# adaLN computed by rows, a gate chain spread over two groups, h normalised by ScalarE, w_out scaled on GpSimd

## The edit

Four parts. (1) The head: silu(c) becomes the stationary operand and w_ada the moving one; ScalarE copies the two rows of 512 that result, four small transpositions turn them into columns. The small constants are loaded from ScalarE's queue instead of behind w_ada, and VectorE waits for them only after mod. (2) The chain of gates: the gate matmuls of the next block move to the end of a group, and the sums, totals, exponent and weights of a block into its first group, instead of the end of the one before. (3) The mixing loop: VectorE no longer centres and gates h; it forms minus mean times rstd, ScalarE normalises h with it, GpSimd multiplies by the gate; z_sum goes ahead of den, and ScalarE's rstd ahead of the second half of the transposed rows. (4) GpSimd scales the rows of w_out between its weightings of v, with two operations instead of VectorE's one.

```diff
     def sp_prog(sp):
         sp.dma_start(out=cT[:], in_=cT_d).then_inc(s_cT, 16)
         sp.dma_start(out=b_adaT[:], in_=b_ada_d).then_inc(s_cT, 16)
+        sp.dma_start(out=cst[:], in_=cst_d).then_inc(s_cst, 16)
         for blk in range(4):
             sp.dma_start(out=wa[blk], in_=w_ada_d[:, blk * 512:(blk + 1) * 512].rearrange("(k p) n -> p k n", p=128)).then_inc(s_wa[blk], 16)
-        sp.dma_start(out=cst[:], in_=cst_d).then_inc(s_cst, 16)
-        for dst, src in ((flags, flags_d), (bsT, bsT_d), (qkw, qkw_d), (qkb, qkb_d),
-                         (fcw, fcw_d), (fcb, fcb_d), (cwk, cw_d), (xe, xe_d), (ef, ef_d), (gbo, gbo_d.partition_broadcast(128)),
-                         (gbs, gb_d.rearrange("a b -> (a b)").partition_broadcast(128)),
-                         (lng, lng_d.partition_broadcast(128)), (mngT, mngT_d), (ln1c, ln1c_d)):
-            sp.dma_start(out=dst[:], in_=src).then_inc(s_consts, 16)
...
         pe.wait_ge(s_siluc, 1)
-        for blk in range(4):
-            b = blk % 2
-            pe.wait_ge(s_wa[blk], 16)
+
+        def ada_T(blk):
+
+            pe.wait_ge(s_modrow, blk + 1)
+            if blk == 0:
+                pe.wait_ge(s_cst, 16)
             if blk >= 2:
                 pe.wait_ge(s_mod, blk - 1)
             for j in range(4):
-                for k in range(8):
-                    mm = pe.matmul(PB[2 + b][:, j * 2:j * 2 + 2], lhsT=wa[blk][:, k, j * 128:(j + 1) * 128], rhs=siluc[:, k, :], start=(k == 0), stop=(k == 7))
+                mm = pe.transpose(PB[2 + blk % 2][:, j * 2:j * 2 + 2], modrow[blk % 2][0:2, j * 128:(j + 1) * 128], ident[0:2, 0:2])
             mm.then_inc(s_adat, 1)
+
+        for blk in range(4):
+            pe.wait_ge(s_wa[blk], 16)
+            if blk >= 2:
+                pe.wait_ge(s_modrow, blk - 1)
+            for k in range(8):
+                mm = pe.matmul(PB[blk % 2][0:2, :], lhsT=siluc[:, k, :], rhs=wa[blk][:, k, :], start=(k == 0), stop=(k == 7))
+            mm.then_inc(s_adaps, 1)
+            if blk:
+                ada_T(blk - 1)
+        ada_T(3)
...
         slot_gates(0)
-        slot_sums(0)
         for n in range(NG):
             sl = GROUPS[n][0]
             for h in range(4):
                 k_mm(n, h)
                 if h < GT[n]:
                     v_mm(n, h)
+                if h == 1 and n in B_FIRST:
+                    slot_sums(BLOCK_OF[n])
                 if n and 2 * h < GT[n - 1]:
                     k_T(n - 1, h)
-                if h == 1 and n in B_LAST and n < NG - 1:
+                if h == 3 and n in B_LAST and n < NG - 1:
                     slot_gates(BLOCK_OF[n] + 1)
                 if h == 1 and n == NG - 1:
                     pe.wait_ge(s_win, 256)
                     own_gates()
                 if n and h == 2:
                     state_mm(n - 1)
-            if n in B_LAST and n < NG - 1:
-                slot_sums(BLOCK_OF[n] + 1)
...
         act.activation(out=siluc[:], in_=cT[:], func=AF.Sigmoid).then_inc(s_sig, 1)
+        for dst, src in ((flags, flags_d), (bsT, bsT_d), (qkw, qkw_d), (qkb, qkb_d),
+                         (fcw, fcw_d), (fcb, fcb_d), (cwk, cw_d), (xe, xe_d), (ef, ef_d), (gbo, gbo_d.partition_broadcast(128)),
+                         (gbs, gb_d.rearrange("a b -> (a b)").partition_broadcast(128)),
+                         (lng, lng_d.partition_broadcast(128)), (mngT, mngT_d), (ln1c, ln1c_d)):
+            act.dma_start(out=dst[:], in_=src).then_inc(s_consts, 16)
+        for blk in range(4):
+            act.wait_ge(s_adaps, blk + 1)
+            if blk >= 2:
+                act.wait_ge(s_adat, blk - 1)
+            act.activation(out=modrow[blk % 2], in_=PB[blk % 2][0:2, :], func=AF.Copy).then_inc(s_modrow, 1)
...
                 k_silu(n, h)
-                if h == 2 and n in B_LAST and n < NG - 1:
-                    slot_gates(BLOCK_OF[n] + 1)
+                if h == 2 and n in B_FIRST:
+                    slot_weights(BLOCK_OF[n])
                 if h == 2 and n == NG - 1:
                     own_softplus()
             if n in B_LAST and n < NG - 1:
-                slot_weights(BLOCK_OF[n] + 1)
+                slot_gates(BLOCK_OF[n] + 1)
...
+        def h_norm(c):
+            act.wait_ge(s_hsh, c + 1)
+            for h in range(4):
+                n, t = 4 * (c % 2) + h, Hq[c % 2][:, h * 128:(h + 1) * 128]
+                ins = act.activation(out=t, in_=t, func=AF.Identity, bias=nmh[:, n:n + 1], scale=rstd[:, n:n + 1])
+            ins.then_inc(s_hn, 1)
...
         for p in range(NT + 4):
+            if 0 <= p - 1 < NT:
+                h_norm(p - 1)
             if 0 <= p - 2 < NT:
                 yT_ev(p - 2)
             if p < NT:
...
                 h2T_ev(p - 4, 0)
             if 0 <= p - 3 < NT:
                 z_norm(p - 3)
+            if p < NT:
+                h_rstd(p)
             if 0 <= p - 4 < NT:
                 h2T_ev(p - 4, 1)
-            if p < NT:
-                h_rstd(p)
...
-        slot_totals(0)
-        slot_exponent(0)
         for n in range(NG):
             sl = GROUPS[n][0]
             for h in range(4):
...
                 k_taps(n, h)
                 if n and 2 * h < GT[n - 1]:
                     k_weight(n - 1, h)
-                if h == 2 and n in B_LAST and n < NG - 1:
-                    slot_gates(BLOCK_OF[n] + 1)
+                if h == 0 and n in B_FIRST:
+                    slot_totals(BLOCK_OF[n])
+                if h == 1 and n in B_FIRST:
+                    slot_exponent(BLOCK_OF[n])
                 if h == 2 and n == NG - 1:
                     own_gates()
-                if h == 3 and n in B_LAST and n < NG - 1:
-                    slot_totals(BLOCK_OF[n] + 1)
             if n in B_LAST and n < NG - 1:
-                slot_exponent(BLOCK_OF[n] + 1)
+                slot_gates(BLOCK_OF[n] + 1)
...
-            if j == 7:
-                dve.wait_ge(s_bce, 1)
-            if j >= 7:
-                w_out_scale(j - 7)
...
-        def h_center(c):
-
-            dve.wait_ge(s_hmv, c + 1)
-            dve.wait_ge(s_ogin[c % 2], 16 * (c // 2 + 1))
-            for h in range(4):
-                t = Hq[c % 2][:, h * 128:(h + 1) * 128]
-                ins = dve.scalar_tensor_tensor(out=t, in0=t, scalar=mv[:, 4 * (c % 2) + h, 0:1], in1=og_in[c % 2][:, h * 128:(h + 1) * 128], op0=ALU.subtract, op1=ALU.mult)
-            ins.then_inc(s_hn, 1)
+        def h_shift(c):
+            dve.wait_ge(s_hrs, c + 1)
+            if c >= 2:
+                dve.wait_ge(s_hn, c - 1)
+            n = 4 * (c % 2)
+            dve.scalar_tensor_tensor(out=nmh[:, n:n + 4], in0=mv[:, n:n + 4, 0], scalar=-1.0, in1=rstd[:, n:n + 4], op0=ALU.mult, op1=ALU.mult).then_inc(s_hsh, 1)
...
         masks(0)
         for p in range(NT + 4):
-            if 0 <= p - 1 < NT:
-                h_center(p - 1)
+            if 0 <= p - 3 < NT:
+                z_sum(p - 3)
             if p < NT:
                 den(p)
             if 0 <= p - 3 < NT:
-                z_sum(p - 3)
                 z_stats(p - 3)
             if p < NT:
                 h_both(p)
                 h_stats(p)
             if p + 1 < NT:
                 masks(p + 1)
+            if p < NT:
+                h_shift(p)
...
+        def w_out_scale(k):
+
+            pool.wait_ge(s_wst[k % 2], 16 * (k // 2 + 1))
+            P.inc(pool.tensor_scalar(out=wst[k % 2], in0=wst[k % 2], scalar1=mngT[:, k:k + 1], scalar2=0.5 if k >= 4 else 1.0, op0=ALU.mult, op1=ALU.mult))
+            pool.wait_ge(P.sem, P.n)
+            pool.tensor_tensor(out=w_out[:, k, :], in0=wst[k % 2], in1=g1bc, op=ALU.mult).then_inc(s_wsc, 1)
+
 
         for c in range(NT - 1, -1, -1):
+            if c % 2 == 1 and c < 15:
+                if c == 13:
+                    pool.wait_ge(s_bce, 1)
+                w_out_scale((13 - c) // 2)
             pool.wait_ge(s_vwf, 2 * (NT - 1 - c) + 2 if c >= 8 else NT)
             pool.tensor_tensor(out=vext[:, c, :, :], in0=vext[:, c, :, :], in1=GW[:, 2, c, 4:8].unsqueeze(2).to_broadcast([128, 4, 129]), op=ALU.mult).then_inc(s_vwr, 1)
...
-        def scale_h(c):
+        w_out_scale(7)
+
+
+        def gate_h(c):
             pool.wait_ge(s_hn, c + 1)
-            pool.wait_ge(s_hrs, c + 1)
+            pool.wait_ge(s_ogin[c % 2], 16 * (c // 2 + 1))
             if c >= 2:
                 pool.wait_ge(s_ytr, c - 1)
-            pool.tensor_tensor(out=yq[c % 2][:, 512:1024].rearrange("p (a b) -> p a b", a=4), in0=Hq[c % 2].rearrange("p (a b) -> p a b", a=4),
-                               in1=rstd[:, 4 * (c % 2):4 * (c % 2) + 4].unsqueeze(2).to_broadcast([128, 4, 128]), op=ALU.mult).then_inc(s_y, 1)
```

More of the change, by code:

```diff
@@ L42 @@
 B_LAST = [max(n for n in range(NG) if BLOCK_OF[n] == b) for b in range(NB)]
+B_FIRST = [min(n for n in range(NG) if BLOCK_OF[n] == b) for b in range(NB)]
 B_NT = [sum(GT[n] for n in range(NG) if BLOCK_OF[n] == b) for b in range(NB)]
@@ L199, in build_nc @@
     m3acc = [acc0[:], m3b[:]]
```

(30 more changed lines are left out.)

## What the kernel has to compute

```python
def mlstm_chunkwise(q, k, v, log_i, log_f, state):   # 2 directions x 4 heads of 128, chunks of 128
...
        s = jnp.einsum('bhtd,bhsd->bhts', qc, kc) * w_intra
        num = jnp.einsum('bhts,bhse->bhte', s, vc) + w_state[..., None] * jnp.einsum('bhtd,bhde->bhte', qc, C)
        den = s.sum(-1) + w_state * jnp.einsum('bhtd,bhd->bht', qc, n)
        h = num / jnp.maximum(jnp.abs(den), jnp.exp(-m_t))[..., None]
...
def mixer_out(y_a, h_b, o_pre, norm_g, w_out):
    y = head_norm(jnp.concatenate([y_a, h_b], -1), norm_g)
    y = jnp.concatenate([y[..., :GMLP_W], y[..., GMLP_W:] * jax.nn.sigmoid(o_pre)], -1)
    return jnp.einsum('blw,wd->bld', y, w_out)

def reference(...):
        mod_x = jnp.einsum('bd,de->be', jax.nn.silu(c), w_ada[l]) + b_ada[l]
        mod_c = jnp.einsum('d,de->e', jax.nn.silu(c_ctx), w_ada[l]) + b_ada[l]
        sh1, sc1, g1, sh2, sc2, g2 = jnp.split(mod_x[:, None, :], 6, axis=-1)
        csh1, csc1, cg1, csh2, csc2, cg2 = jnp.split(mod_c, 6, axis=-1)
...
        hc = ctx * (1 + csc1) + csh1
        pc_m = jnp.einsum('bld,dn->bln', hc, w_in[l][:, 2 * GMLP_W:])
        _, _, ctx_state = mlstm_branch(pc_m, *mparams, zero_state(B))
...
        hx = x * (1 + sc1) + sh1
        px = jnp.einsum('bld,dn->bln', hx, w_in[l])
        ya = gmlp_mix(px[..., :GMLP_W], px[..., GMLP_W:2 * GMLP_W], gmlp_ln_g[l], gmlp_ws[l], gmlp_bs[l])
        hb, o_pre, _ = mlstm_branch(px[..., 2 * GMLP_W:], *mparams, ctx_state)
        x = layer_norm(ALPHA * x + g1 * mixer_out(ya, hb, o_pre, mix_norm_g[l], w_out[l]), ln1_g[l], ln1_b[l])
        f_x = conv_ffn(x * (1 + sc2) + sh2, w_up[l], ffn_conv_w[l], ffn_conv_b[l], w_down[l], rows)
        x = layer_norm(ALPHA * x + g2 * f_x, ln2_g[l], ln2_b[l])
```

## Where the time went without the edit

| | |
|---|---|
| median of three runs | 1319.13 us |
| profiled execution, slowest core's span | 1322.12 us, 1320.6 us |
| TensorE busy | 1102.5 us (83%) |
| VectorE busy | 875.9 us (66%) |
| ScalarE busy | 595.0 us (45%) |
| GpSimd busy | 620.7 us (47%) |
| busy in 750 to 800 us (mixing loop) | TensorE 37.85, VectorE 46.08, ScalarE 31.56, GpSimd 28.13 us |
| DMA share in 100 to 200 us | 0.86 |

### Profiler output for the unedited kernel

How to read it: one execution, slowest core, us unless ns; L and a number is a source line. 1 busy time by engine, 2 the same in 40 slices (tenths; PEclk the granted TensorE clock), 3 DMA queues, 4 the chain that set the end, 5 groups by cost and what they waited for, 6 DMA issues and landing times.

```text
span 1320.6 us, 21297 instructions; the slowest of 8 cores (1304.2 to 1320.6 us)
## 1 busy us (share of the span) xinstructions
PE 1102.5 (83%) x6646; PEld 593.9 (45%) x6646; DVE 875.9 (66%) x1939; ACT 595.0 (45%) x1111; POOL 620.7 (47%) x585
## 2 busy tenths in 40 slices
PE   2777899999988988973347777589999999999995
PEld 2775446464543443432234444334444444444442
DVE  0014544757579778786968999647777777756755
ACT  0006565444444544535636666656565656510000
POOL 3026733316027667571303654645555555434554
PEclk9998888999999998985568777889999999999998
DMA  9917991503014143251323574225464464233232
GB/s 198 255 40 218 208 265 65 193 2 128 2 33 142 56 156 103 75 169 55 104 65 117 132 153 132 100 48 65 49 68 53 53 68 49 33 116 128 99 128 80
DMA packets 110319, 138.64 MB, mean 105 GB/s; under 512 B 55296, under 2 KB 62720, under 8 KB 110208
## 3 DMA queue, kind: packets, MB, share of 16 engines
q1 hardware_dynamic: 54704, 114.22, 27.1%
q0 software_dynamic: 55504, 23.06, 15.2%
HBM read 137.24 MB, written 23.07 MB: 121 GB/s over the span
## 4 chain that ended last, share of the span: by engine, by line
PE 57%; DVE 23%; issue 9%; ACT 4%; SPq 4%; POOL 1%; DMA 1%; DVEq 1%; POOLq 0%; ACTq 0%
PE pball L820 22%; PE pball L838 11%; PE pball L566 6%; PE pball L575 5%; PE pball L629 4%; DVE s_arena L1432 3%; PE pball L510 2%; SPq L375 2%; DVE s_arena L1354 2%; PE pball L636 2%; DVE s_arena L1298 1%; DVE s_arena L1296 1%; DVE s_st L1445 1%; DVE s_arena L1440 1%; DVE s_arena L1413 1%
## 5 line engine op out<-in xcount | busy, mean ns | idle before, releaser
L820 PE MATMUL pball<-s_arena 128*128 128x512 bf16 x1344 | 292.6, 381 | 2.0 <-ACT s_arena L1041 2.0
L820 PEld LDWEIGHTS pball<-s_arena 128*128 128x128 bf16 x1344 | 132.0, 98 | 162.4 <-issue 5.5
L1542 POOL TENSOR_SCALAR s_arena<-s_arena,s_mod 128x512 bf16<-128x512 f32 (+1 forms) x144 | 108.8, 774 | 190.0 <-PE pball L575 73.1
L838 PE MATMUL pball<-s_arena 128*128 128x512 bf16 x672 | 145.4, 379 | 0.7 <-DMA s_arena<-w_down 0.7
L1077 ACT ACTIVATE s_xt<-pball,s_fcb,s_fcw 128x512 f32<-128x512 f32 x112 | 87.1, 778 | 82.1 <-PE pball L820 82.1
L629 PE MATMUL pball<-s_arena 128*128 128x512 bf16 x512 | 118.9, 385 | 3.5 <-ACT s_xt L930 3.0
L1483 DVE SCALAR_TENSOR_TENSOR s_xt<-pball,s_fcw,s_xt 128x504 f32<-128x504 f32 x112 | 82.7, 738 | 57.7 <-ACT s_xt L1077 57.7
L778 PE MATMUL pball<-s_arena 128*128 128x512 bf16 x256 | 83.5, 487 | 41.1 <-DVE s_arena L1440 40.7
L1640 POOL TENSOR_TENSOR s_arena<-s_xt 128x512 bf16<-128x512 f32 x56 | 71.3, 1272 | 98.5 <-ACT s_xt L1068 98.5
L566 PE MATMUL pball<-s_arena 128*128 128x512 bf16 (+1 forms) x448 | 114.2, 405 | 0.0
L1173 DVE SCALAR_TENSOR_TENSOR s_arena<-pball,s_cwk,s_arena 128x511 f32<-128x511 f32 (+1 forms) x56 | 39.8, 712 | 101.6 <-ACT s_arena L892 101.1
(11 more groups left out here) (201 smaller groups left out, 2107.7 us busy)
## 6 DMA issues: line engine op xcount, KB each, us to landing
s_arena<-xoT SPq DMA_DIRECT2D x12, 2048.0 KB, 9.9
s_arena<-w_ada SPq DMA_DIRECT2D x64, 256.0 KB, 3.7
s_arena<-w_up POOLq DMA_DIRECT2D x42, 256.0 KB, 4.9
s_arena<-w_ada SPq DMA_DIRECT2D x4, 2048.0 KB, 31.4
s_arena<-xT SPq DMA_DIRECT2D x4, 2048.0 KB, 8.4
s_xt<-x SPq DMA_DIRECT2D x16, 512.0 KB, 4.7
x1s<-s_arena SPq DMA_DIRECT2D x16, 512.0 KB, 2.9
s_arena<-x1s SPq DMA_DIRECT2D x16, 512.0 KB, 3.5
```

What stands on the lines that cost most here:

```text
L820: mm = pe.matmul(PB[2 * (u % 4) + w], lhsT=w_up[fc % NWU][:, w, k, :], rhs=h2T[:, k, g * 512:(g + 1) * 512], start=(k == 0), stop=(k == 7))
L838: mm = pe.matmul(PB[b + hlf], lhsT=gT[fc][:, i * 128:(i + 1) * 128], rhs=w_dn[fc][:, hlf * 512:(hlf + 1) * 512], start=(fc == 0), stop=(fc ...
L1542: ins = pool.tensor_scalar(out=hTs[sl % 2][:, k, g * W:(g + 1) * W], in0=xin[:, k, :], scalar1=mod[:, 8 + k, vec:vec + 1], scalar2=mod[:, ...
```

## A guess before measuring

TensorE was taken to bound the projections and the ConvFFN, which stay unchanged, and to wait in the stages touched. Savings of 20 (head), 10 (gates), 32 (loop) and zero (w_out) sum to 62 us: 1257 us, range 1234 to 1284.

## Measured

Change in run time: -3.9%.

The changed kernel took 1269.11 us (median of four runs; three took 1265.81 to 1269.79) against 1319.34 us: a ratio of 0.9609, 95% interval 0.9581 to 0.9637, some 50 us. Ratios and ranges leave out runs in which a die's granted clock fell for long, such as the changed kernel's fourth (1403 us); one profile, that of the order of z alone, has a short fall in it, which cost two cores 15 us in the groups and left its loop at 187.8 to 190.9 us on all eight.

A forecast was written before the change was run, and what follows sets the result against it.

The forecast's parts named there:

- head: Head, adaLN: constants on another queue and blocks of 512-column matmuls make mod ready near 60 to 67 us, 20 us less.
- gates: Ends of early groups: spreading the chain over two groups hides 10 of TensorE's 19 us of waits.
- mixing loop: Mixing loop: a pass falls from about 11.6 to near 9.6 us, 2 us saved sixteen times, 32 us.
- w_out: Scaling w_out on Pool: frees VectorE but can delay the weightings of v; counted as zero.
- The four centring operations: Mixing loop: centring and gating h cost VectorE four operations of 1071 ns, 4.3 us of each pass.
- The price of a block: Head, adaLN: 16 matmuls of 512 columns at 506 ns each, 8 us a block.
- The way to a slower kernel: Loop: ScalarE limits at over 13 us a pass; state steps: Pool's scaling stalls 20 us; about 1330 us, slower 0.03.

The follow-up runs named there:

- the order of z alone: The kernel before with only the sum of z put first in VectorE's pass, before centring and gating h; 1306.72 to 1321.08 us, 0.9911 of the kernel before.

## Review

### Why the prediction was right, and which of its terms were off

The forecast was 1257 us, from terms of 20 us (head), 10 us (gates), 32 us (mixing loop) and zero (w_out); 1269.11 us were measured, 50 us less than before instead of 62.

**The main cause of the gain is the mixing loop, about 25 of the 50 us.** With its part alone the kernel took 0.9751 of the time before, and the loop 173.1 us instead of 198.3 (medians of the eight cores). The mechanism was forecast: VectorE was the busiest engine there (89.77 of 100 us on core 2), ScalarE takes over the normalisation and becomes the limit (95.78 of 100 us). ScalarE's work in a pass, which is the time from one tile to the next, was forecast at 8.7 us and measured at 8.4 us of a pass of 8.76.

**The mis-sized term is the loop's: 32 us forecast, 25.7 measured.** It was 16 times the difference of two passes, 11.6 us before and 9.6 us after, and both were put too long. The old pass was read on the slowest core. On five of the eight cores eight or nine of the 15 passes took 10.3 us; on the two cores with the longest loops (207 us, against 198.3 for the median) most took 11.2 to 12.1 us. The new pass took 8.7 to 8.8 us for the most part on every core: the 0.9 us that the forecast left above ScalarE's work did not come. From 10.3 to 8.76 us, 16 times, is 25 us, an estimate that meets the 25.7 measured. That 32 came no further off is luck, for the two errors cancelled in part.

The four centring operations, too, were read at their dearest: 1071 ns each on the slowest core in 700 to 840 us, 1051 ns on the other core with a loop of 207 us, and 762 to 861 ns on the six others. The end is set by the slowest core, but which core that is differs from run to run; the loop's gain was 23 to 35 us core by core.

**The granted clock is not what the 25 us came from.** On core 0 before, passes of 10.3 us ran at a granted clock of 1.00, the level of 2.4 GHz, and so did the passes of 8.76 us after. The passes of 11.2 to 12.0 us on that core had a granted clock of 0.85, 0.85 and 0.72, so a lower clock goes with the further gain of the slowest cores; which of the two came first no run shows.

**The loop needed both of its steps, which the forecast priced as one.** The sum of z moved ahead alone, with the centring left on VectorE, took the loop from 198.3 to 188.9 us. The centring moved away alone, with the sum behind the denominators, took it to 187.6. Both took it to 172.6: 25.7 us, more than 9.4 and 10.7 together. Neither "VectorE had too much work" nor "the sum stood in the wrong place" explains the loop by itself; the expectation that the order no longer matters once VectorE is relieved was wrong by 15 us. With the centring away and the sum behind the denominators, the 1.23 us sum stands in series between the denominators and h, and VectorE's small shift took 1300 to 1588 ns (medians by core) instead of 616 to 620. How the 15 us divide between these two was not measured.

**Head: 20 us forecast, 15.7 measured** (95.6 to 79.9 us with the gates' chain left as before). The forecast had w_ada's data land as early as before, so that only the last block would stand behind them, and mod ready at 60 to 67 us; that step failed. mod was ready at 67.6 to 72.1 us by core, median 68.9, against a median of 85.7 before. The first block began at 27.6 to 29.2 us, before the change at 22.1 to 23.8; the second waited on every core and began at 40.9 to 45.0 us, where before it had followed the first without a wait, at 36 to 38 us; on six of the eight cores the third or the fourth waited for its transfer too. w_ada's transfers took a median of 31 to 33 us from issue to landing before, by core, and 36 to 40 us after. Which of the transfers that now run beside them does this was not tested; with the constants on the new queue and the blocks as before it was 37.9 us on the slowest core.

The price of a block came out near the estimate, 7.0 to 9.9 us by core and block against 8, but with some luck: the estimate took the mean of a bf16 matmul on a core with a granted clock of 0.82, and these matmuls are float32. With the constants on the new queue but the blocks by columns, 13.7 us each, the head took 91.0 us against 95.6 before; the gates' chain, worth 5.0 us in the head, had its new place there, so the new queue without the rows gave nearly nothing. Rows with the constants on the old queue were not tried.

The trace shows what a block cost by columns: 64 loads of 128 columns of float32, 333 ns each by the record (median), each for a matmul of two columns; by rows, 16 loads of two columns at 85 ns and 16 matmuls of 512 columns at 592 ns. The records overlap: the 64 pairs took 13.7 us, 214 ns a pair, and the 16 took 7.03 us in the fourth block of every core, 439 ns each. The Trainium skill says in "TensorE: Matmul & The Clock Gate", section "LDWEIGHTS (loading the stationary operand)", that a load's time goes by its columns. The trace agrees in the direction, not in the size: an estimate from the page's formula is 107 ns for 128 columns and 2 ns for two, against 333 and 85 ns by the record and 214 ns by the rate of the 64 pairs.

**Gates: 10 us forecast, 10 measured.** With the chain put back at the ends of the groups the kernel took 1279 us. By stages that is 5.0 us in the head, before the first key matmul, and 6.4 in the groups; the forecast had looked for all of it in the groups. TensorE's waits for the chain had fallen from 19.1 to 9.4 us, about as forecast.

**w_out: zero forecast, zero measured, from two effects.** With the scaling back on VectorE the kernel took 1268.4 and 1268.9 us, against 1265.8 to 1269.8: the state steps were 3.7 us shorter, the loop 2.2 us longer. GpSimd's two operations delay its weightings of v, and TensorE's wait for them was 21.1 us with the scaling on GpSimd and 8.4 us with it on VectorE (core 2).

**The way to a slower kernel that the forecast named was right in kind.** ScalarE did become the limit of the loop and GpSimd's scaling did delay the state steps, but at 8.76 us a pass and not 13, and by 3.7 us and not 20.

### What to carry to other kernels

Where an engine is nearly full and another engine waits for one of its operations, taking work off it and moving the awaited operation ahead can be one change: each alone gave about 10 us here, both 26. The work of the engine that becomes the limit was the best forecast of the new pass (8.7 us against 8.76 measured; the 9.6 us with a margin on top was worse). Take the old pass from all cores, not from the slowest. Here a product of a float32 matrix, 1024 by 512, with two vectors was cheaper with the vectors stationary: 7 to 10 us a block instead of 13.7. Data that was early enough before a change need not be so after it: w_ada landed later once other loads had left its queue.

### What the runs showed of the hardware

An operation of VectorE that reads two SBUF operands can take as long as the GpSimd operation beside it. Centring h before the change, core 1 (min/median/max in ns), and adding the second direction to h, of the same size but with one operand from PSUM:

```profile
L1432 DVE SCALAR_TENSOR_TENSOR s_arena<-s_arena,s_mv x64: 336/344/2469, 671.8 to 839.6; 128x128 f32<-128x128 f32 x64
```

```profile
L1413 DVE SCALAR_TENSOR_TENSOR s_arena<-pball,s_rden,s_arena x64: 340/343/352, 668.2 to 832.7; 128x128 f32<-128x128 f32 x64
```

The medians agree; only the first has a tail, up to 2469 ns. On all eight cores the 328 centring operations that overlapped neither of the two operations of GpSimd's affine took 332 to 351 ns, and all 136 that took over 400 ns overlapped one; 48 that overlapped stayed shorter. In the kernel with the sum of z put back, core 2, the shift and GpSimd's operation stand side by side (start, us):

```profile
707.84 2.13 DVE L1450 SCALAR_TENSOR_TENSOR s_nmh<-s_mv,s_rstd 128x4 f32<-128x4 f32 x1
```

```profile
707.60 2.36 POOL L1643 TENSOR_TENSOR s_arena<-s_arena 128x1024 f32<-128x1024 f32 x1
```

Both end near 709.97 us, though the shift takes 151 to 162 ns in the four passes without a GpSimd operation beside it. So the four centring operations were dear, up to 1071 ns on average in the slowest core's loop, because they ran beside GpSimd's affine. On ScalarE the normalisation lasts 492 ns an operation, and four take 1.35 us. The Trainium skill has a rule for this in "SBUF — State Buffer", section "SBUF: two separate sides": VectorE's operations with two SBUF inputs and GpSimd's operations that read SBUF hold one port pair in turn, each for its whole length. The trace agrees, with 2.13 us against 0.15.

The granted clock of TensorE in 680 to 780 us was 0.82 to 0.97 by core before the change, between its levels of 1.2 and 2.4 GHz, and 0.97 to 1.00 after it; the loop's time by core spread over 195.3 to 207.4 us before and over 171.3 to 172.9 us after. The two cores at 0.82 had the longest loops before, 207 us. Pass by pass on core 0, 10.3 us went with a granted clock of 1.00 and 11.2 to 12.0 us with 0.72 to 0.85. No run separates what of the longer passes the clock made and what the waits did.
